# A mixture of experts inside a two-layer decoder step: two experts of 64 rows in one tile, five weight slots, token lists built on the chip

## The chip, the cores and the metric

The kernel runs on one core of one Trainium2 chip. The metric is the device time of one execution in microseconds. Three runs of the kernel before took 2119.0, 2119.52 and 2125.15 us; their median is 2119.52 us. TensorE is PE in the profile, VectorE is DVE, ScalarE is ACT, GpSimd is POOL, and SyncE, which here only issues transfers, is SP.

## What is computed

One inference step of a small decoder of two layers over 520 rows (512 prompt tokens and 8 sample tokens, width 1024, all in 32-bit floats). Layer 0 mixes tokens with an mLSTM, layer 1 with sparse attention (a query keeps its best 128 keys of the prompt). Both layers also attend to 256 memory tokens, and both end with the same hierarchical mixture of experts. Cut to what matters here:

```python
N_GROUPS, EXP_PER_GROUP, N_EXPERTS, D_EXPERT, TOP_K_EXP = 4, 8, 32, 256, 2

def hier_moe(x, wg, bg, we, be, w_up, w_gate, w_down):
    g_prob = softmax(xf @ wg + bg);  g_sel = argmax(g_prob)           # one group of 4 per row
    e_logits = (xf @ we + be)[its group]                               # 8 experts of that group
    top_p, top_i = top_k(softmax(e_logits), TOP_K_EXP)                 # 2 experts per row
    gate = one_hot(group) * (g_w * within)
    for every expert e:
        h = silu(xf @ w_gate[e]) * (xf @ w_up[e])                      # 1024 -> 256
        out = out + (h * gate[:, e]) @ w_down[e]                       # 256 -> 1024

x = LN(alpha * x + mixer(x));  x = LN(alpha * x + hier_moe(x))
```

An expert's three matrices are 1 MB each (1024 KB), so the 32 experts of a layer are 96 such transfers. A row goes through 2 experts, so a layer has 2 x 520 = 1040 (row, expert) pairs. How many rows each expert gets follows from the inputs and this routing: in layer 0 the largest counts are 116 (expert 23), 112 (expert 5), 88 (expert 1), 55 and 50, in layer 1 they are 115 (expert 25), 54, 52, 50 and 48; no expert has more than 128 rows in either layer.

## The kernel before, in words

Everything is written for the engines one by one, with semaphores between them; there is no planner, and each engine's instructions run in the order in which its function issues them. A layer is a chain of stages (token mixer, memory attention, output projection and first norm, router, experts, second norm) with a barrier of all engines between most of them (`stage_end`).

The experts' stage. After the barrier SP at once issues the weights of experts 0 to 3 into four slots of `WE` (`GRP = 4`, three transfers for each expert, `load` in `sync_experts`). Meanwhile DVE works the routing out (`dve_route`): group and experts of every row, then `route_ready`; PE counts with matmuls against triangles and ones how many rows of an expert lie ahead of each row (lines 1036 to 1043); DVE makes of that the cell of each (row, expert) pair: tile e for the first 128 rows of expert e, further tiles behind 32 for what is over. POOL zeroes a list in DRAM, scatters the row numbers into it with ten indirect transfers (`L2074`), reads it back (`L2077`), and then gathers the 128 rows of a tile with one indirect transfer each (`fetch`, `L2093`), two tiles ahead. A tile always moves 128 rows; unused places gather row 0.

One tile is one expert (`step` in `pe_experts`, `act_experts`, `dve_experts`). PE: gate and up together, eight matmuls with 128 gathered rows as the stationary and 512 columns of weights moving (`L891`); then the transposes of the next tile's rows (`turn_tokens`, `L866`); then the down projection of the tile before, four matmuls of 512 columns (`down`, `L878`); then two transposes of the hidden rows (`L900`). Each of these matmuls is two records in the trace. ACT takes silu and half the copies out of PSUM, DVE the product and the other half. SP waits for `down_done` of a tile, loads the expert that comes four later into the slot, and stores all 128 rows of the result to `expert_out` in DRAM (`put`, `L2286`). The loop runs over groups of four tiles; with no count over 128 that is 32 tiles in each layer.

At the end DVE waits for the last stores, and POOL gathers the two result rows of each of the 520 rows with ten indirect transfers (`L2107`) for the second norm, whose first DVE instruction is line 1948.

Elsewhere the change touches the prompt part of the sparse attention in layer 1. Its 32 units (8 heads, 4 blocks of queries, 128 to 512 keys) each take three matmuls into one PSUM bank (`logits`): queries by keys, the position bias, and identity by mask (-1e30 where a key is left out). DVE takes the row maximum from the bank (`L1655`), ACT the exponential (`L1244`), DVE normalises, PE transposes (`L541`), and every fourth unit multiplies values. Between them PE also works off the sample tokens' values (`sample_values`, `L774`), which SP loads page by page (`L2207`): eight matmuls with 32 stationary columns each, whose four strips write partitions 0, 32, 64 and 96 of one bank:

```python
for b in range(4):
    mm_ = T.matmul(bank[32 * b:32 * b + 32, :], PTS[:, 2 * pair + n, 32 * g:32 * g + 32], VV[:, n, b, :], ...)
```

At the start POOL also writes 4 MB of x into the spare tiles of `expert_out`, so that nothing undefined is ever read there.

Of the kernel before, what the change touches and what calls it, by code (L numbers as in the profile page):

```python
# [35 lines left out]
GRP = 4  # L36
# [4 lines left out]
       ("iota", NE), ("e8", 64), ("e84", 32), ("seln", 4 * 128), ("hsel", 8), ("e64", 8), ("tokid", NT),  # L41
       ("iota8", 8), ("h32", 4), ("e32", 8), ("quad", 8), ("own4", 8), ("b4", 4), ("pmk", 32)]
# [11 lines left out]
def constants():  # L54
# [23 lines left out]
    put("tokid", 128.0 * np.arange(NT)[None] + p)  # L78
    put("iota8", np.tile(np.arange(8)[None], (128, 1)))
# [97 lines left out]
def build(nc, a, o, scratch):  # L177

    with ExitStack() as ctx:
# [156 lines left out]
        SC = {1: SC1, 2: SC2, 3: Region(mem, ct_at + 4 * TT, ct_at + 8 * TT).take(SEQ)}  # L336
        S_T = r1t
# [28 lines left out]
        HT = mo.take(2, 128)  # L366
        OUT = mo.take(2, D)
# [5 lines left out]
        rt = {n: mo.take(NT, NE) for n in ("l2", "eq", "c", "oh1", "oh2", "l3", "both", "pos", "t")}  # L373
        rg = {n: mo.take(NT, NG) for n in ("e", "eq", "c", "oh")}
        rs = {n: mo.take(NT) for n in ("gm", "gw", "m1", "m2", "d", "e2", "w1", "mn", "g1", "g2")}
        cnt, over, incl, excl = mo.take(NE), mo.take(NE), mo.take(NE), mo.take(NE)
        et1, et2, et3 = mo.take(8, NE), mo.take(8, NE), mo.take(8)
        ngf = mo.take(2)
        r2 = {n: mo.take(2 * NT) for n in ("e", "p", "q", "ot", "t", "row", "cell")}
        ROWI = mo.take(2, NT, dtype=U32)  # L380
        CELLI = mo.take(2, NT, dtype=U32)
        TOKI = mo.take(NT, dtype=U32)
        ETI = mo.take(8, dtype=I32)
        NGI = mo.take(1, dtype=I32)
        LZ = mo.take(LW, dtype=U32)
        LST = mo.take(LW, dtype=U32)
        IDX = mo.take(GRP, dtype=U32)
# [20 lines left out]
        def stage_end(eng, name):  # L408
# [15 lines left out]
            "amax", "anorm", "lnvar", "lnstd", "lnscale", "lnx", "gained", "x_norm", "x1_out", "kix_in0", "kix_in1", "v_in0", "v_in1", "v_used", "own_ready", "kv_in0", "kv_in1", "kv_in2", "kv_in3",  # L424
            "kv_done", "wm_ready", "smask", "sqm", "lnew", "smax", "sexp", "snorm", "pnew", "pm8", "krow_out", "experts_out",
            "ohs_in", "router_in", "lnf_in", "router_lin", "router_exp", "e2_lin", "e2_exp", "route_ready",
            "table_ready", "zeroed", "scattered", "ids_in", "y_in0", "y_in1", "y_in2", "y_in3", "y_in4", "cells_ready")}
# [40 lines left out]

        SCORES = [(i, g) for i in range(1, 4) for g in range(8)]
        SCORE_STEP = 3  # L470
        VALUES_AT = {3 * b + 9: b for b in range(NB)}
        block = ctx.enter_context(nc.Block())


# [1934 lines left out]
```

## Time and profile before

| what | value |
|---|---|
| median of the three runs | 2119.52 us |
| the profiled execution | 2120.42 us |
| its span in the trace | 2118.7 us |
| mean granted TensorE clock | 0.856 of full |
| PE busy | 1754.9 us (83%) |
| weight loads on PE busy | 933.6 us (44%) |
| DVE busy | 771.7 us (36%) |
| ACT busy | 326.4 us (15%) |
| POOL busy | 290.9 us (14%) |
| read from and written to DRAM | 348.57 MB and 51.06 MB |

The profile is one execution. Busy time is a union: two matmuls that run at once in the array count once in it, while "mean ns" is that of one instruction. The profiled execution lies 1.7 us over its span and 0.9 us over the median of the runs. The span is cut below into stretches, each with the busy time of the engines, the granted clock (1.00 is 2.4 GHz, 0.50 is 1.2 GHz) and what the transfers moved.

### The profile page before, as it was taken

The numbers are of one execution on the slowest core, as the hardware profiler recorded it, in microseconds if no ns is written. First come the engines' busy times: TensorE is split into PE (matmuls) and PEld (weight loads), VectorE is DVE, ScalarE is ACT, GpSimd is POOL, SyncE is SP. The second block draws the span as 40 slices with busy tenths as digits, with TensorE's granted clock in tenths as the row PEclk, the third lists the DMA queues.
The fourth block names the chain that finished last, engine by engine and source line by source line (L and its number), as shares of the span: only waits on it lengthen the run. The fifth ranks groups of instructions, "written<-read, shape, count | busy, mean of one in ns | idle before, by whom it ended". The sixth has DMA issues, their size and how long they took to land. (4 is left out here: it accounts for less than half of the span.)

```text
span 2118.7 us, 17726 instructions
## 1 busy us (share of the span) xinstructions
PE 1754.9 (83%) x5764; PEld 933.6 (44%) x5764; DVE 771.7 (36%) x1529; ACT 326.4 (15%) x677; POOL 290.9 (14%) x354
## 2 busy tenths in 40 slices
PE   7999987882999999919978993598698299999990
PEld 4454753352444444416743461244335144444440
DVE  1330477133121111160645399733713311211216
ACT  1101242010111111120011230111111011111111
POOL 0111120022110010040000181000002210110105
PEclk9999966885999999959956895799787599999995
DMA  6131045016599999544354121055501669999953
GB/s 223 52 145 60 16 151 182 0 41 258 219 363 367 367 365 373 223 170 151 88 190 116 44 76 60 10 176 185 178 1 41 268 235 368 369 367 367 367 205 121
DMA packets 125728, 400.42 MB, mean 189 GB/s; under 512 B 27751, under 2 KB 31911, under 8 KB 101078
## 3 DMA queue, kind: packets, MB, share of 16 engines
q1 hardware_dynamic: 107678, 338.93, 45.0%
q0 software_dynamic: 17984, 60.69, 7.6%
q8 instruction: 33, 0.54, 0.1%
q14 instruction: 33, 0.27, 0.0%
HBM read 348.57 MB, written 51.06 MB: 189 GB/s over the span
## 5 line engine op out<-in xcount | busy, mean ns | idle before, releaser
L492 PE MATMUL psum<-mem 128*128 128x512 f32 (+12 forms) x2044 | 754.7, 523 | 48.0 <-DVE mem L1647 21.1
L492 PEld LDWEIGHTS psum<-mem 128*128 128x128 f32 (+7 forms) x2044 | 369.0, 196 | 388.1 <-issue 309.0
L891 PE MATMUL psum<-mem 128*128 128x512 f32 x1024 | 456.9, 598 | 2.4 <-DVE mem L1874 2.4
L891 PEld LDWEIGHTS psum<-mem 128*128 128x128 f32 x1024 | 190.2, 191 | 224.0 <-issue 224.0
L878 PE MATMUL psum<-mem 128*128 128x512 f32 x512 | 230.5, 592 | 2.3 <-DVE mem L1886 2.3
L1881 DVE TENSOR_TENSOR mem<-mem,psum 128x256 f32<-128x256 f32 x64 | 27.1, 423 | 423.1 <-ACT mem L1307 423.1
L878 PEld LDWEIGHTS psum<-mem 128*128 128x128 f32 x512 | 92.1, 190 | 94.9 <-issue 92.2
L541 PE MATMUL psum<-mem 128*128 128x128 f32 (+11 forms) x370 | 71.0, 329 | 73.3 <-DVE mem L1730 27.7
L1976 POOL TENSOR_TENSOR mem<-mem 128x1024 f32<-128x1024 f32 (+1 forms) x20 | 52.4, 2619 | 503.7 <-ACT mem L1264 503.7
L866 PE MATMUL psum<-mem 128*128 128x128 f32 x528 | 71.3, 279 | 58.8 <-DMA mem<-x,mem 58.8
L1070 ACT ACTIVATE mem<-psum 128x260 f32<-128x260 f32 (+9 forms) x131 | 58.6, 470 | 348.7 <-PE psum L492 245.7
L1870 DVE COPY mem<-psum 128x512 f32<-128x512 f32 x64 | 44.4, 693 | 182.4 <-PE psum L878 182.4
L866 PEld LDWEIGHTS psum<-mem 128*128 128x128 f32 x528 | 70.2, 192 | 89.9 <-DMA mem<-x,mem 59.0
L1374 DVE COPY mem<-psum 128x256 f32<-128x256 f32 (+7 forms) x90 | 40.9, 463 | 171.5 <-PE psum L492 157.2
L541 PEld LDWEIGHTS psum<-mem 128*128 128x128 f32 (+11 forms) x370 | 49.4, 156 | 116.2 <-DVE mem L1730 34.3
L2084 POOL COPY mem<-mem 128x1 uint32 (+1 forms) x68 | 12.6, 185 | 597.0 <-PE psum L866 592.5
L1307 ACT ACTIVATE mem<-psum 128x256 f32<-128x256 f32 x64 | 24.7, 386 | 423.4 <-PE psum L891 423.4
L485 PE MATMUL psum<-mem 128*128 128x128 f32 (+1 forms) x176 | 32.7, 349 | 66.1 <-DVE mem L1764 54.5
L1295 ACT ACTIVATE mem<-psum 128x512 f32<-128x512 f32 x64 | 38.4, 600 | 216.3 <-PE psum L878 216.3
L2093 POOL DMA_INDIRECT mem<-x,mem x66 | 63.9, 968 | 30.4 <-issue 23.7
L1566 DVE MAX8 mem<-mem 8x8 f32<-8x1025 f32 (+3 forms) x80 | 65.9, 823 | 2.6
L1567 DVE MATCH_REPLACE8 mem<-mem 8x1025 f32<-8x1025 f32 (+3 forms) x80 | 64.5, 806 | 0.0
(320 smaller groups left out, 1328.2 us busy)
## 6 DMA issues: line engine op xcount, KB each, us to landing
mem<-in_w_exp_gate SPq DMA_DIRECT2D x64, 1024.0 KB, 7.2
mem<-in_w_exp_up SPq DMA_DIRECT2D x64, 1024.0 KB, 9.6
mem<-in_w_exp_down SPq DMA_DIRECT2D x64, 1024.0 KB, 12.1
expert_out<-mem SPq DMA_DIRECT2D x64, 512.0 KB, 13.1
mem<-in_cache_k SPq DMA_DIRECT2D x64, 256.0 KB, 2.9
mem<-in_cache_v SPq DMA_DIRECT2D x64, 256.0 KB, 2.9
mem<-in_w_in_mlstm SPq DMA_DIRECT2D x5, 2048.0 KB, 8.5
mem<-in_w_in_dsa SPq DMA_DIRECT2D x5, 2048.0 KB, 9.1
```

The lines of the kernel that those rows point to most:

```text
L492: mm_ = T.matmul(bank[:rows, at:at + ncol], lhs, rhs, start=(k == 0), stop=(k == len(terms) - 1))
L541: mm_ = T.transpose(bank[:n, at:at + p], src, ident[:p, :p])
L866: mm_ = T.transpose(psum[:, 4 + half, q * 128:(q + 1) * 128], v[:, 4 * half + q, :], ident)
L878: mm_ = T.matmul(psum[:, 2 + half, :], HT[:, q, :], WE[:, j, 2, c0:c0 + 512], start=(q == 0), stop=(q == 1))
L891: mm_ = T.matmul(psum[:, j % 2, :].rearrange("p (m f) -> p m f", m=2), XET[:, j % 2, k, :], wv[:, k], start=(k == 0), stop=(k == KD - 1))
L1070: ring.free(A.activation(dst, bank, func, scale=scale), key)
L1374: ring.free(V.tensor_copy(dst, bank), key)
L1566: seq(dve, "dve", V.max(m8[:src.shape[0]] if src.shape[0] == 128 else s8[:src.shape[0]], src))
L1567: seq(dve, "dve", V.match_replace(work, m8[:src.shape[0]] if src.shape[0] == 128 else s8[:src.shape[0]], src, TAKEN))
L1870: V.tensor_copy(OUT[:, (j - 1) % 2, 512:1024], psum[:, 3, :]).then_inc(m["out_b"], 1)
L1976: P.tensor_tensor(X[:n, i], X[:n, i], gb[:n, 0], ALU.mult).then_inc(s["gained"], 1)
L2093: P.indirect_dma_start(XE[:, j % 2, :], None, xd, bass.IndirectOffsetOnAxis(ap=IDX[:, j:j + 1], axis=0)).then_inc(m["gathered%d" % (j % 2) ...
```

## The change

- **Tiles.** Experts are ranked by their count (the five whose weights are loaded blindly, 0 to 4, keep ranks 0 to 4). A layer is 17 steps written out: ranks 0 and 1, ranks 2 and 3, then ranks 4, 5 and 6 alone with 128 rows each, then twelve pairs up to ranks 29 and 30. In a pair each expert has 64 rows: rows 0 to 63 of the tile belong to one, 64 to 127 to the other. A loop follows with one pass for rank 31 and one for each further tile of an expert that has more rows than its cell. By the counts above layer 0 has one such tile (expert 1, 88 rows), so two passes, and layer 1 has one pass.
- **Slots.** Five instead of four. Gate and up have a semaphore of their own (`w_gu`), down another (`w_dn`); gate and up of the next expert of a slot are issued after `gu_done`, its down after `down_done`, and which expert that is SP reads from the ranks. To make room, gathered rows and their transposes (`XE`, `XET`) lie where the transposed activations were.
- **Lists.** Who sits in which place is worked out by DVE with one-hot products and ten matmuls (`L532` in the changed file) instead of the list in DRAM. Unused places carry a row number out of bounds, and the transfer skips them.
- **Results.** POOL scatters the result rows straight to (row, first or second expert) with one indirect transfer a step; SP then reads the 520 x 2 rows with five plain transfers.
- **Attention.** The mask's matmul is gone; DVE adds the mask as it takes the maximum, in one instruction, writes the sum to SBUF and frees the bank; ACT reads it there.
- The 4 MB written at the start are gone; the constants grow by 176 columns.

The core of the diff:

```diff
-GRP = 4
+SLOTS = 5
+FULL = 3
+STEPS = [(0, 1), (2, 3)] + [(4 + f,) for f in range(FULL)] + [(q, q + 1) for q in range(4 + FULL, NE - 1, 2)]
+NS = len(STEPS)
...
-        WE = mo.take(GRP, 3, 2 * D)
-        XE = mo.take(2, D)
-        XET = mo.take(2, KD, 128)
+        WE = mo.take(SLOTS, 3, 2 * D)
+        turned = xt_reuse.overlay()
+        XE = turned.take(2, D)
+        XET = turned.take(2, KD, 128)
...
-                product(pe, ("al", h, i), "act",
+                product(pe, ("al", h, i), "dve",
                         [(AQT[p0:p0 + 64, h // 2, i * 128:(i + 1) * 128], AKT[p0:p0 + 64, h // 2, 0:w]),
-                         (C("flip"), HK[:, h % 2, x0:x0 + w]),
-                         (ident, MASK[:, i, 0:w])], 128, w)
+                         (C("flip"), HK[:, h % 2, x0:x0 + w])], 128, w)
...
-                    V.tensor_reduce(anm[:, n:n + 1], bank[:, 0:(i + 1) * 128], AX.X, ALU.max,
-                                    negate=True).then_inc(s["amax"], 1)
+                    ins = V.tensor_tensor_reduce(ML[:, n % 2, 0:w], bank[:, 0:w], MASK[:, i, 0:w], -1.0, 3e38, ALU.add,
+                                                 ALU.min, anm[:, n:n + 1])
+                    ring.free(ins, ("al", h, i))
...
+            def strips(slots):
+                n = 128 // len(slots)
+                return [(j, slice(n * i, n * (i + 1))) for i, j in enumerate(slots)]
+
+            def gate_up(par, slots):
+                wv = [WE[:, j, 0:2, :].rearrange("p m (k f) -> p k m f", k=KD) for j, _ in strips(slots)]
+                for k in range(KD):
+                    for w, (j, rows) in zip(wv, strips(slots)):
+                        mm_ = T.matmul(psum[rows, par, :].rearrange("p (m f) -> p m f", m=2), XET[:, par, k, rows],
+                                       w[:, k], start=(k == 0), stop=(k == KD - 1))
+                mm_.then_inc(m["gu_done"], 1)
+
+            def down(slots):
                 for half in range(2):
                     for q in range(2):
                         c0 = q * D + half * 512
-                        mm_ = T.matmul(psum[:, 2 + half, :], HT[:, q, :], WE[:, j, 2, c0:c0 + 512],
-                                       start=(q == 0), stop=(q == 1))
+                        for j, rows in strips(slots):
+                            mm_ = T.matmul(psum[rows, 2 + half, :], HT[:, q, rows], WE[:, j, 2, c0:c0 + 512],
+                                           start=(q == 0), stop=(q == 1))
                 mm_.then_inc(m["down_done"], 1)
...
+            fetch(0, GETI[:, 0:1], None)
+            fetch(1, GETI[:, 1:2], None)
+            for t in range(NS):
+                if t + 2 <= NS:
+                    fetch(t % 2, GETI[:, t + 2:t + 3], t + 1)
+                put(t % 2, t, PUTI[:, t:t + 1])
...
+            for j in range(SLOTS):
+                load_gate_up(j, j)
+                load_down(j, j)
+            wait_routed(sp, l, "ranks_ready")
+            for t in range(NS):
+                sp.wait_ge(m["gu_done"], t + 1)
+                for q in STEPS[t]:
+                    if q + SLOTS < NE:
+                        load_gate_up(q % SLOTS, expert(slice(q + SLOTS, q + SLOTS + 1)))
+                if t > 0:
+                    sp.wait_ge(m["down_done"], t)
+                    for q in STEPS[t - 1]:
+                        if q + SLOTS < NE:
+                            load_down(q % SLOTS, expert(slice(q + SLOTS, q + SLOTS + 1)))
...
+            with sp.If(loops > 1):
+                with sp.Fori(1, loops) as g:
+                    sp.wait_ge(m["down_done"], g + NS)
+                    e = expert(bass.ds(g + NE - 1, 1))
+                    load_gate_up(LAST_SLOT, e)
+                    load_down(LAST_SLOT, e)
+            sp.wait_ge(s["experts_out"], l + 1)
+            for i, (t0, n) in enumerate(TILES):
+                r0 = 2 * TT * l + t0
+                v = scratch["y"][r0:r0 + n, :]
+                sp.dma_start(YG[:n, i], bass.AP(v.tensor, v.offset, [[D, n], [TT * D, 2], [1, D]])
+                             ).then_inc(s["y_in%d" % i], 16)
```

How the work stands on three engines. PE at the start of an experts' stage, before (line 866 are the tokens' transposes, 891 gate and up, 878 down, 900 the hidden rows' transposes):

```order
L866 MATMUL psum<-mem 128x128 x8
L891 MATMUL psum<-mem 128x512 x8
L866 MATMUL psum<-mem 128x128 x8
L900 MATMUL psum<-mem 128x128 x2
L891 MATMUL psum<-mem 128x512 x8
L866 MATMUL psum<-mem 128x128 x8
L878 MATMUL psum<-mem 128x512 x4
L900 MATMUL psum<-mem 128x128 x2
```

and now, with the same four in lines 902, 913, 922 and 929:

```order
L902 MATMUL psum<-mem 128x128 x8
L913 MATMUL psum<-mem 64x512 x16
L902 MATMUL psum<-mem 128x128 x8
L929 MATMUL psum<-mem 128x128 x2
L913 MATMUL psum<-mem 64x512 x16
L902 MATMUL psum<-mem 128x128 x8
L922 MATMUL psum<-mem 64x512 x8
L929 MATMUL psum<-mem 128x128 x2
L913 MATMUL psum<-mem 128x512 x8
```

The order of the four is the same; a pair has twice the matmuls of gate, up and down, each of half the rows, and one set of transposes for two experts. SP in the middle of a stage, before (one tile):

```order
L2277 ISA [waits down_done_1]
L2277 DMA mem<-in_w_exp_gate 128x2048
L2277 DMA mem<-in_w_exp_up 128x2048
L2277 DMA mem<-in_w_exp_down 128x2048
L2286 ISA [waits out_b_1,out_a_1]
L2286 DMA expert_out<-mem 128x1024
```

and now (lines 2371 gate and up, 2375 down, 2379 the read of the expert's number):

```order
L2379 TENSOR_LOAD mem [waits gu_done_1]
L2379 ISA x2
L2371 ISA
L2371 DMA mem<-in_w_exp_gate 128x2048
L2371 DMA mem<-in_w_exp_up 128x2048
...
L2379 TENSOR_LOAD mem [waits down_done_1]
L2379 ISA x2
L2375 ISA
L2375 DMA mem<-in_w_exp_down 128x2048
```

The store of the result has left SP; down's weights come behind the next step's gate and up. POOL in the middle of a stage, before:

```order
L2084 COPY mem<-mem 128x1
L2093 DMA mem<-x_1,mem 128x1024
L2084 COPY mem<-mem 128x1
L2093 DMA mem<-x_1,mem 128x1024
```

and now:

```order
L2169 DMA mem<-x_1,mem 128x1024 x3
L2178 DMA expert_out<-mem 5120x1024
L2169 DMA mem<-x_1,mem 128x1024
L2178 DMA expert_out<-mem 5120x1024
```

POOL has taken over the store, and a gather stands in its queue behind the store of an earlier step.

## Rows read from the trace of the kernel before

**Rows 1.** The page, busy time of each engine in the whole span.
```profile
PE 1754.9 (83%) x5764; PEld 933.6 (44%) x5764; DVE 771.7 (36%) x1529; ACT 326.4 (15%) x677; POOL 290.9 (14%) x354
```
**Rows 2.** Stretches: start:end, length, busy (records) of five engines, clock, transfers' share, GB/s.
```profile
565.00:885.00 320.00, 320.00 (x952) 157.97 (x952) 59.63 (x112) 44.17 (x84) 31.06 (x54) 1.00 0.96 357
480.95:906.02 425.07, 379.39 (x1136) 190.72 (x1136) 88.69 (x208) 55.48 (x102) 49.86 (x80) 0.93 0.85 317
1641.37:2066.02 424.65, 379.30 (x1136) 190.71 (x1136) 88.71 (x208) 55.48 (x102) 49.86 (x80) 0.93 0.85 318
```
**Rows 3.** Timeline (start, us, engine, line, shape, records), PE, one tile of layer 0.
```profile
885.15 7.04 PE L891 MATMUL psum<-mem 128*128 128x512 f32 x16
...
892.03 1.05 PE L866 MATMUL psum<-mem 128*128 128x128 f32 x8
...
892.91 3.60 PE L878 MATMUL psum<-mem 128*128 128x512 f32 x8
...
896.35 0.39 PE L900 MATMUL psum<-mem 128*128 128x128 f32 x2
```
**Rows 4.** Transfers by issue: times issued, KB each, median us to landing.
```profile
mem<-in_w_exp_gate SPq DMA_DIRECT2D x64, 1024.0 KB, 7.2
...
expert_out<-mem SPq DMA_DIRECT2D x64, 512.0 KB, 13.1
...
mem<-in_cache_v SPq DMA_DIRECT2D x64, 256.0 KB, 2.9
...
mem<-x,mem POOLq DMA_INDIRECT x66, 6.8
```
**Rows 5.** A stretch with the experts' weights alone under way, layer 0.
```profile
492.00:496.00 4.00, 4.00 (x27) 3.73 (x26) 0.00 (x0) 0.00 (x0) 0.00 (x0) 0.50 1.01 426
```
**Rows 6.** Timeline, start of the experts' stage of layer 0.
```profile
480.95 0.34 SPq L2277 DMA_DIRECT2D mem<-in_w_exp_gate  x1
...
490.12 0.33 DVE L1811 TENSOR_TENSOR mem<-mem 128x160 f32<-128x160 f32 x1
...
495.65 2.48 PE L1043 MATMUL psum<-mem 128*128 128x32 f32 x10
...
523.24 1.02 POOL L2093 DMA_INDIRECT mem<-x,mem  x1 [0.32 <-issue]
...
530.20 10.05 PE L891 MATMUL psum<-mem 128*128 128x512 f32 x16 [0.88 <-DVE mem L1874]
```
**Rows 7.** Timeline, end of the experts' stage of layer 0.
```profile
901.73 0.69 DVE L1870 COPY mem<-psum 128x512 f32<-128x512 f32 x1 [4.06 <-PE psum L878]
...
906.02 0.15 DVE L1941 COPY mem<-mem 128x1 f32<-128x1 f32 x1 [3.59 <-DMA expert_out<-mem]
...
913.12 1.29 DVE L1948 SCALAR_TENSOR_TENSOR mem<-mem 128x1024 f32<-128x1024 f32 x1 [6.95 <-DMA mem<-expert_out,mem]
```
**Rows 8.** Timeline, PE, four strips of 32 columns each, layer 1.
```profile
1374.76 1.93 PE L774 MATMUL psum<-mem 128*32 128x512 f32 x16
```
**Rows 9.** Groups of instructions by shape: busy us, mean ns of one | idle before.
```profile
L541 PEld LDWEIGHTS psum<-mem 128*64 128x64 f32 x64 | 9.5, 161 | 12.0 <-issue 10.5
...
L1655 DVE TENSOR_REDUCE mem<-psum 128x1 f32<-128x512 f32 x8 | 5.5, 692 | 19.0 <-PE psum L492 19.0
```
**Rows 10.** Timeline, SP and PE, sparse attention of layer 1.
```profile
1376.58 8.01 SPq L2207 DMA_DIRECT2D mem<-in_cache_v  x8
...
1393.91 3.04 PE L492 MATMUL psum<-mem 64*128 64x512 f32 x6
...
1401.10 1.13 PE L492 MATMUL psum<-mem 64*128 64x128 f32 x6
...
1411.92 1.06 PE L774 MATMUL psum<-mem 128*32 128x512 f32 x8 [3.48 <-DMA mem<-in_cache_v]
1412.91 5.41 PE L492 MATMUL psum<-mem 64*128 64x512 f32 x6
...
1463.56 1.07 PE L774 MATMUL psum<-mem 128*32 128x512 f32 x8 [3.33 <-DMA mem<-in_cache_v]
```

More of the change, by code:

```diff
@@ L432, in build, with slot_use @@
             for l in range(DEPTH)]
+        for j in range(SLOTS):
+            if j != LAST_SLOT:
+                loaded = {"w_gu%d" % j: sem("w_gu%d" % j), "w_dn%d" % j: sem("w_dn%d" % j)}
+                for m in moe:
+                    m.update(loaded)
+        def slot_use(l, q):
+            j = q % SLOTS
+            return q // SLOTS + 1 + (l * len(range(j, NE, SLOTS)) if j != LAST_SLOT else 0)
         def w_cols(w, c0):
@@ L1032, in _ @@
                 stage_end(pe, "pe")
-                pe.wait_ge(s["route_ready"], l + 1)
+                wait_routed(pe, l, "route_ready")
+                bank = ring.open(pe, (l, "count"), "dve")
+                for i, (t0, n) in enumerate(TILES):
+                    T.matmul(bank[:, 0:NE], C("ones", n), rt["both"][:n, i, :], start=(i == 0), stop=(i == NT - 1))
+                for i, (t0, n) in enumerate(TILES):
+                    mm_ = T.matmul(bank[:NE, NE:NE + 1], rt["both"][:n, i, :], C("ones", n)[:, 0:1], start=(i == 0),
+                                   stop=(i == NT - 1))
+                ring.close(mm_)
                 bank = ring.open(pe, (l, "before"), "dve")
@@ L1287, in act_experts, with put_half @@
             m = moe[l]
[L1289 to L1295 removed]
+            def put_half(par, t, before):
+                act.wait_ge(m["down_done"], t + 1)
+                if before is not None:
+                    act.wait_ge(m["put%d" % par], before)
+                A.activation(OUT[:, par, 0:512], psum[:, 2, :], ACT.Copy).then_inc(m["out_a"], 1)
@@ L1312, in act_experts @@
-            act.wait_ge(s["table_ready"], l + 1)
-            groups = act.value_load(NGI[0:1, 0:1], min_val=0, max_val=(MTILES - NE) // GRP) + NE // GRP
-            tokens(0, 1)
-            for j in range(GRP):
-                step(0, j, True)
-            with act.Fori(1, groups) as g:
-                for j in range(GRP):
-                    step(g, j, False)
-            put_half(groups, 0, False)
+                if free is not None:
+                    act.wait_ge(m["h_made"], free)
@@ L1322, in _ @@
+            loops = act.value_load(NGI[0:1, 0:1], min_val=1, max_val=LOOP_MAX)
+            with act.Fori(0, loops) as g:
+                hidden(1, g + NS, g + NS)
+                tokens(1, g + NS + 2)
+                put_half(1, g + NS, 16 * (g + NS // 2))
         @block.scalar
@@ L1818, in dve_route @@
             S(V.tensor_tensor(rs["g2"], rs["g1"], rs["e2"], ALU.mult))
+            x = ex
+            bank = ring.full(dve, (l, "count"))
+            V.tensor_copy(x["cnt"], bank[:, 0:NE])
+            ring.free(V.scalar_tensor_tensor(keyc_[:NE], bank[:NE, NE:NE + 1], 64.0, C("keyc", NE), ALU.mult, ALU.add),
+                      (l, "count"))
+            ring.read(dve, (l, "count"))
+            S(V.scalar_tensor_tensor(x["keys"], x["cnt"], 64.0, C("keyr"), ALU.mult, ALU.add))
+            S(V.tensor_scalar(x["gt"][:NE], x["keys"][:NE], keyc_[:NE], None, ALU.is_gt))
@@ new lines, in dve_route @@
+            bank = ring.full(dve, (l, "rank"))
+            V.tensor_copy(ETI[0:1, 0:NE], bank[0:1, NE:2 * NE]).then_inc(s["routed"], 1)
+            ring.free(V.tensor_copy(x["rank"], bank[:, 0:NE]), (l, "rank"))
+            ring.read(dve, (l, "rank"))
+            S(V.tensor_scalar(x["cap"], x["rank"], 4.0, None, ALU.is_ge))
+            S(V.scalar_tensor_tensor(x["cap"], x["rank"], float(3 + FULL), x["cap"], ALU.is_le, ALU.mult))
+            S(V.tensor_scalar(x["cap"], x["cap"], 64.0, 64.0, ALU.mult, ALU.add))
```

460 lines of the change are left out of this document (238 added, 222 removed).

## The prediction

> **What bounds the kernel now.** I read the busy times first, then the span cut into stretches, then the timeline of single stages. PE is busy for 1754.9 us, 83% of the span [rows 1], and the stretches show where: the experts' stage takes 425.07 us in layer 0 and 424.65 us in layer 1, two fifths of the span together [rows 2]. Within it PE never rests (320.00 of 320 us), its clock is full, and the transfers are at a share of 0.96 and 357 GB/s [rows 2]. The 952 records there are 28 tiles of 34, so a tile takes 11.43 us. The timeline of one tile adds up to that: 7.04 for gate and up, 1.05 and 0.39 for transposes, 3.60 for down, each overlapping the next a little [rows 3]. So two limits lie close together: PE sets the pace, and the transfers would take nearly as long. The reader is to see that halving PE's work alone lands on the transfers, so I need the price of both.
>
> **Transfers.** A tile moves three matrices of 1024 KB, 3.146 MB, and gathers and stores 512 KB each [rows 4]. Weights alone run at 426 GB/s [rows 5], so an expert's weights take 7.38 us. At a share of 0.96 of 11.43 us the tile keeps the transfers busy for 10.97 us; the other 3.6 us are the gather and the store of 128 rows, 0.028 us a row.
>
> **The experts' stage after the change.** PE: a pair has 32 records of gate and up and 16 of down where a tile has 16 and 8, in two strips of 64 columns. Four strips of 32 columns show what strips do: 16 records of 512 columns took 1.93 us at full clock [rows 8], 0.12 us each, where a full-width record costs 7.04/16 = 0.44 [rows 3]. Strips run at once. I therefore take two strips of 64 in the time of one, and a pair then costs PE what a tile costs now, 11.4 us. Transfers: a pair needs 14.76 us for weights and about 61 filled rows at 0.028, 1.7 us: 16.5 us. The transfers become the bound, PE waits 5 us a pair, and I add the stage up along them. Times count from the first weight transfer.
>
> 1. Until the gather. The first gather now starts at 523.24 - 480.95 = 42.3 us [rows 6]. Line 1811 ends at 490.45 in both. PE's counting behind it lasts to 498.13 [rows 6]; in the new order DVE gets its first counts after 20 of the records, 4 us. DVE then has some 45 steps between the 0.15 of a column [rows 7] and the 0.33 of 160 elements [rows 6], one of 1280 elements (an estimate by the element from line 1811, 1.4) and three of 320 (0.5 each), 14 us, and waits 2 for the ranks; ten matmuls for the lists add 20 records at 0.25 (line 1043's price [rows 6]), 5 us. That is 25 us, so the gather starts 34.9 us in. What falls away are the ten scatters, the read back and their waits.
> 2. The first gate and up starts 6.96 us behind the gather now [rows 6]; I keep that: 41.9. It runs from half clock, 10.05 us [rows 6], and SP issues the next weights at 53. The five slots were full at 37, so the transfers idle 16 us.
> 3. From 53 the transfers carry 27 experts (199.3 us) and 1040 rows (29.3): the last byte lands at 281.6. The first two steps free four slots in some 23 us, 30 us of transfers; that backlog is what the three single steps (11.4 on PE, 7.4 of transfers each) eat, so I add no more idling.
> 4. The tail. Gate and up of the last pair can start 9.8 us before the last byte (rank 31's three matrices and rank 30's down lie behind). From there 7.0, 1.05, down 3.5, 0.8 for the hidden rows and their copy, down 3.5, then the single pass 7.0 + 1.05 + 0.8 + 3.5, a copy 0.7: 19 us behind the last byte with a microsecond of latency. The store then takes 3.6 us [rows 7] plus 1 for an indirect issue: layer 1's stage ends at 306 instead of 424.65, **118 us** less.
> 5. Layer 0 has the second pass, and nothing is loaded ahead for it: after down it reads a number and issues (2), loads gate and up (4.9 and 1 to land), runs at half clock at first (10), then 2 + 1 + 4: 25 us. Stage 331, **94 us** less.
>
> **The other parts.** Reading the results: from line 1941 to line 1948 pass 7.1 us now [rows 7]; a plain transfer of 1 MB needs 0.4 + 2.5 + 1: 3.2 us less, twice, **6 us**. DVE's and POOL's norm chain behind it stays. Attention: a head's four units shed a third of the records of line 492; from 3.04 for 512 keys to 1.13 for 128 [rows 10] that is 2.6 us a head, 20 for all. But PE already waits there for the pages of values (3.48, 3.33 us [rows 10]): eight issues take 8.0 us [rows 10], landing 2.9 more [rows 4] and the hand-over one, 11.9 us, and from line 774's first record at 1374.76 [rows 8] to its last group at 1463.56 [rows 10] seven rounds pass, 12.7 us each. So the middle can give only 0.8 a round, and what is outside (11 units at 0.64, less the first three, which wait for the mask anyway) 5: **10 us** taken, bounds 0 and 20. DVE's fused add and maximum is not in the trace; a reduce of 512 takes 0.69 [rows 9], twice that if both inputs are read in turn. DVE is idle over half of that stretch, so either is hidden but for its latency. Moving the store to POOL puts a gather behind it (1.3 us): it then has 7 us of the next gate and up to land in, where a gather took 6.8 [rows 4]; a microsecond may show while PE sets the pace, none when it waits for weights. The 4 MB at the start are waited for by no one: 0. DVE's scaling of x moves into the first five steps, where DVE is idle: 0. The constants grow by 90 KB, 0.2 us on the way to the first matmul.
>
> **Sum.** 118 + 94 + 6 + 10 = 228 off the profiled 2120.4: 1892.4. The runs' median is 0.9 us lower, well inside all this; I say **1893**. The bounds of the unknown prices: if rows lie wholly beside the weights, 29 us a layer less, 1835; if a gather or a store costs 1.8 us however many rows are skipped, 18 tiles x 3.6 = 65 instead of 29, 36 us a layer more, 1965; without a gain in attention 10 more. That makes **1840 to 1980**.
>
> **Rivals.**
> - *The weight loads of strips are not hidden.* A load of 64 columns took 0.16 us [rows 9]; two between each pair of records make 0.75 of 0.43, a pair 12 + 6 + 1.4 = 19.4 us, PE is the bound again: 14 x 19.4 + 3 x 11.4 + 41.9 + 17 = 365 in layer 1, 60 more, twice: 2013. Against it: in a tile the loads stand beside the records, 0.44 each, and the four strips had eight loads in 1.93 us. The Trainium skill (TensorE: Matmul & The Clock Gate, Part 3: Packing small matmuls) says that a weight load overlaps running matmuls only when it goes to other rows of the array, which strips of columns do not; by that rule the time would be this one. The tile's own rows speak against it. Chance 0.07.
> - *Strips of 64 do not overlap at all*: 14 + 7 + 1.4 = 22.5 a pair, 14 x 22.5 + 34 + 41.9 + 17 = 408 and 433: only 9 gained with the rest of 16, about 2095. Only the width differs from the strips seen. Chance 0.08.
> - *The clock stays down* (the slower side). A wait of 3.48 us is followed by 5.41 us for what takes 3.04 [rows 10], and here PE waits 5 us in every pair. If the clock never comes back, a pair costs 23 us, above the transfers' 16.5: 14 x 23 + 3 x 23 + 41.9 + 30 = 463 and 500: 113 more, less 16, about **2217**. It decides from a pair of 16.5 us on. But a PE that takes 23 us no longer waits, and the first tile's 10.05 us show the clock back after some 6 us of work [rows 6]; a dip costs 2.4 us, and 11.4 + 2.4 still fits under 16.5. Chance 0.02.
> - *The transfers fall short of 426 GB/s* because down's weights are issued late or the buffers are too shallow. In the order SP issues, the queue holds over 15 us of work at each hand-over; at the 357 GB/s of now for the weights, 8.8 us each, it would be 38 a layer more, 1969, inside the range.
>
> **How the numbers follow.** The sum's case has 0.80, and its range holds the rivals of short transfers; the two rivals of strips have 0.15 together, the clock 0.02, and 0.03 is for what I do not see. Under 0.3% (6 us) a measurement of this kernel can hardly tell from no change. Faster by more: the sum and the strips' rivals, most of the rest, 0.95; the same 0.02; slower 0.03.
>
> **What would show it.** In layer 1 the stage should last about 306 us, with the transfers' share near 1 from 55 us into it and PE busy about 70%; a pair of gate and up (32 records) should take 7 us, the first gather start 35 us in. Two passes in layer 0, the second some 25 us. If a pair takes 12 or 14 us, a rival of strips is right; if the clock shows 0.50 throughout, the third; if the transfers' share is well under 0.9 while PE waits, my picture of the queue is wrong. A stage of 340 us with a share of 1 would mean that skipped rows are paid.

## The result, and the profile after

The changed kernel takes **1999.21 us** (median of four runs, 1996.99 to 2005.25); beside the kernel before the ratio is 0.9428, 95% interval 0.9402 to 0.9454. It is faster by 120 us where 226 were forecast, and lies outside the range of 1840 to 1980. The profiled execution took 2000.1 us, its span is 1998.1.

The page of the changed kernel: busy times, as in [rows 1], two groups of instructions (busy, mean ns | idle before, releaser), and transfers by issue, as in [rows 4].

```profile
PE 1524.5 (76%) x5522; PEld 774.8 (39%) x5522; DVE 721.4 (36%) x1467; ACT 284.9 (14%) x596; POOL 252.5 (13%) x265
...
L913 PE MATMUL psum<-mem 128*64 128x512 f32 (+1 forms) x1040 | 268.5, 604 | 11.7 <-DMA mem<-in_w_exp_up 8.9
...
L902 PE MATMUL psum<-mem 128*128 128x128 f32 x312 | 62.0, 362 | 133.1 <-DMA mem<-x,mem 133.1
...
mem<-in_w_exp_gate SPq DMA_DIRECT2D x65, 1024.0 KB, 8.2
mem<-in_w_exp_up SPq DMA_DIRECT2D x65, 1024.0 KB, 10.4
```

PE is busy 230 us less, but stands idle for 133.1 us ahead of line 902, the transposes of the tokens, and what ends that idling is the gather. Gate and up (line 913) wait only 11.7 us, 8.9 of them in the second pass of layer 0: PE hardly ever waits for weights. That is the opposite of what was forecast.

Stretches of the changed kernel, columns as in [rows 2]: pairs of layer 0, then each experts' stage from its first weight transfer to line 2000 (the counterpart of line 1941 in the kernel before).

```profile
600.00:780.00 180.00, 142.50 (x585) 52.96 (x585) 23.01 (x43) 16.45 (x31) 20.40 (x21) 0.89 0.95 368
482.47:859.99 377.52, 275.14 (x1064) 117.19 (x1064) 64.20 (x163) 34.97 (x63) 42.91 (x49) 0.84 0.76 298
1594.82:1948.38 353.56, 259.80 (x1030) 111.00 (x1030) 62.08 (x159) 33.38 (x60) 39.97 (x42) 0.85 0.80 309
```

The stages take 377.52 and 353.56 us; forecast were 331 and 306, so they are 46.5 and 47.6 us too long. That is 94 of the 106 us missed. Against [rows 2] they are 47.5 and 71.1 us shorter. The rest of the 120.6 us between the two spans: 3.0 us behind the last stage, 0.5 between the stages, and 1.5 lost ahead of the first weight transfer (which starts between 477.6 and 484.4 in the profiles of this study, whatever the edit).

One pair in the timeline of PE, to be read beside [rows 3], then in the same timeline DVE's copy and POOL's store and gather:

```profile
644.45 1.97 PE L902 MATMUL psum<-mem 128*128 128x128 f32 x8 [4.40 <-DMA mem<-x,mem]
646.35 5.46 PE L922 MATMUL psum<-mem 128*64 128x512 f32 x16
651.74 0.50 PE L929 MATMUL psum<-mem 128*128 128x128 f32 x2
652.17 7.10 PE L913 MATMUL psum<-mem 128*64 128x512 f32 x32
663.43 1.87 PE L902 MATMUL psum<-mem 128*128 128x128 f32 x8 [4.16 <-DMA mem<-x,mem]
```

```profile
651.86 0.69 DVE L1963 COPY mem<-psum 128x512 f32<-128x512 f32 x1 [4.71 <-PE psum L922]
...
653.41 1.01 POOL L2178 DMA_INDIRECT expert_out<-mem  x1 [16.90 <-DVE mem L1963]
654.73 1.01 POOL L2169 DMA_INDIRECT mem<-x,mem  x1 [0.31 <-issue]
```

These lines close a ring. From the transposes at 644.45 to the next at 663.43: 1.90 us of transposes, 5.51 of down until DVE starts, 0.69 of copy, 0.86 until POOL's store, 1.32 to the gather that stands behind it, and 8.70 until PE can use the rows: 18.98. Gate and up (7.10) are over at 659.27 and hide less than the gather needs. Nearly every step waits in this way. PE's waits between 520 and 860 (us in total, times, longest; the longest, 8.3, is the wait for the very first gather and no part of the ring):

```profile
PE psum L902 <- DMA mem<-x,mem: 65.9, 17, 8.3
```

After each of these waits the granted clock is lower (0.89 on average over the stretch of the pairs, 1.00 in [rows 2]): the transposes take 1.87 to 1.97 us and down 4.6 to 5.8, where 1.16 and 3.65 are seen at full clock, 2.4 us more in all on average over the three waits between 644 and 682. Between the pair whose gate and up start at 632.95 and the last rank at 817.58 lie ten steps, 18.5 us each. The seven steps ahead of them (526.44 to 632.95) take 106.5 us.

Landing in the stretch of the pairs (issues, KB, median us from issue to landing):

```profile
mem<-in_w_exp_up SPq DMA_DIRECT2D x20, 1024.0 KB, 10.2
mem<-in_w_exp_down SPq DMA_DIRECT2D x19, 1024.0 KB, 7.9
expert_out<-mem POOLq DMA_INDIRECT x11, 8.9
mem<-x,mem POOLq DMA_INDIRECT x10, 8.5
```

A weight matrix of 2.46 us (7.38 / 3) lands after 8 to 10: only three or four are under way at a time. The queue is shallow because slots come free late. A share of 0.95 at 368 GB/s is therefore not the sign of a bound.

Other steps answer well. The timeline of PE at the start (beside [rows 6]) and in the second pass of layer 0, then DVE's line 2000 and its first norm (beside [rows 7]):

```profile
526.44 9.12 PE L913 MATMUL psum<-mem 128*64 128x512 f32 x32 [0.88 <-DVE mem L1967]
...
537.53 7.10 PE L913 MATMUL psum<-mem 128*64 128x512 f32 x32 [0.53 <-DVE mem L1967]
...
840.36 9.21 PE L913 MATMUL psum<-mem 128*128 128x512 f32 x16 [8.94 <-DMA mem<-in_w_exp_up]
```

```profile
859.99 0.15 DVE L2000 COPY mem<-mem 128x1 f32<-128x1 f32 x1 [3.49 <-DMA expert_out<-mem]
865.28 1.29 DVE L2045 SCALAR_TENSOR_TENSOR mem<-mem 128x1024 f32<-128x1024 f32 x1 [5.14 <-DMA mem<-expert_out]
```

Gate and up of a pair, 32 records, take 7.10 us at full clock, a whole tile 7.04 [rows 3]: two strips cost what one tile costs. The first gather starts at 517.27, 34.8 us in (forecast 34.9), the first gate and up 44.0 us in (41.9), since they come 9.2 us behind the gather and not the 7.0 that step 2 kept.

### The profile page after: what moved, and what is told of

It reads as the page before. It is cut to its first block, busy times and chain, and to the rows that moved or that the text cites. A ratio compares the mean times of both kernels' runs of the same rounds, so it can differ in the third digit from the quotient of the medians.

```text
span 1998.1 us, 16624 instructions
## 1 busy us (share of the span) xinstructions
PE 1524.5 (76%) x5522; PEld 774.8 (39%) x5522; DVE 721.4 (36%) x1467; ACT 284.9 (14%) x596; POOL 252.5 (13%) x265
## 4 chain that ended last, share of the span: by engine, by line
PE 50%; DVE 19%; DMA 17%; SPq 5%; issue 5%; POOL 2%; ACT 2%; POOLq 0%; PEldq 0%; DVEq 0%; PEld 0%; ACTq 0%
PE psum L532 26%; DMA mem<-x,mem 13%; PE psum L922 8%; DVE mem L1636 4%; DVE mem L1635 3%; PE psum L902 3%; SPq L2268 2%; PE psum L913 2%; PE psum L581 2%; POOL expert_out L2178 2%; PE psum L1068 1%; DVE mem L1963 1%; DVE mem L2047 1%; PE psum L551 1%; PE psum L567 1%
## 5 line engine op out<-in xcount | busy, mean ns | idle before, releaser
L532 PE MATMUL psum<-mem 128*128 128x512 f32 (+12 forms) x2020 | 750.6, 526 | 45.1 <-DVE mem L1939 19.1
L532 PEld LDWEIGHTS psum<-mem 128*128 128x128 f32 (+7 forms) x2020 | 367.5, 199 | 382.0 <-issue 305.9
L913 PE MATMUL psum<-mem 128*64 128x512 f32 (+1 forms) x1040 | 268.5, 604 | 11.7 <-DMA mem<-in_w_exp_up 8.9
L922 PE MATMUL psum<-mem 128*64 128x512 f32 (+1 forms) x520 | 168.3, 733 | 4.2 <-DVE mem L1977 4.2
L902 PE MATMUL psum<-mem 128*128 128x128 f32 x312 | 62.0, 362 | 133.1 <-DMA mem<-x,mem 133.1
L913 PEld LDWEIGHTS psum<-mem 128*64 128x64 f32 (+1 forms) x1040 | 90.2, 144 | 165.1 <-issue 162.2
L902 PEld LDWEIGHTS psum<-mem 128*128 128x128 f32 x312 | 50.0, 207 | 164.5 <-DMA mem<-x,mem 143.1
L1973 DVE TENSOR_TENSOR mem<-mem,psum 128x256 f32<-128x256 f32 x37 | 15.7, 423 | 263.5 <-ACT mem L1375 263.5
L2178 POOL DMA_INDIRECT expert_out<-mem x37 | 37.2, 1006 | 514.0 <-DVE mem L1963 512.4
L922 PEld LDWEIGHTS psum<-mem 128*64 128x64 f32 (+1 forms) x520 | 51.0, 179 | 98.5 <-issue 96.0
L1967 DVE COPY mem<-psum 128x512 f32<-128x512 f32 x39 | 27.0, 692 | 157.6 <-PE psum L902 157.6
L1963 DVE COPY mem<-psum 128x512 f32<-128x512 f32 x37 | 25.7, 693 | 145.2 <-PE psum L922 145.2
L1635 DVE MAX8 mem<-mem 8x8 f32<-8x1025 f32 (+3 forms) x80 | 65.9, 823 | 2.7
L1652 DVE TENSOR_TENSOR mem<-mem,psum 128x1024 f32<-128x1024 f32 x32 | 38.9, 1215 | 47.8 <-DMA mem<-in_cache_k 47.0
L525 PEld LDWEIGHTS psum<-mem 128*128 128x128 f32 (+1 forms) x176 | 27.8, 207 | 70.2 <-DVE mem L1839 58.0
## 6 DMA issues: line engine op xcount, KB each, us to landing
mem<-in_w_exp_up SPq DMA_DIRECT2D x65, 1024.0 KB, 10.4
mem<-in_w_mem_kv SPq DMA_DIRECT2D x4, 2048.0 KB, 16.5
```

The costliest lines, as they stand in the source:

```text
L525: mm_ = T.transpose(bank[:, j * n:j * n + n], v[:, 4 * half + j, :], ident[:n, :n])
L532: mm_ = T.matmul(bank[:rows, at:at + ncol], lhs, rhs, start=(k == 0), stop=(k == len(terms) - 1))
L902: mm_ = T.transpose(psum[:, 4 + half, q * 128:(q + 1) * 128], v[:, 4 * half + q, :], ident)
L913: mm_ = T.matmul(psum[rows, par, :].rearrange("p (m f) -> p m f", m=2), XET[:, par, k, rows], w[:, k], start=(k == 0), stop=(k == KD - 1))
L922: mm_ = T.matmul(psum[rows, 2 + half, :], HT[:, q, rows], WE[:, j, 2, c0:c0 + 512], start=(q == 0), stop=(q == 1))
L1635: seq(dve, "dve", V.max(m8[:src.shape[0]] if src.shape[0] == 128 else s8[:src.shape[0]], src))
```

## The experiments

The changed kernel is the base, 1999.21 us, unless another is named; every ratio is to the kernel before, timed beside it. "Stages" are the times of the experts' stages of layers 0 and 1, as above.

### The gather ahead of the store

```diff
+            fetch(0, GETI[:, 2:3], 1)
             for t in range(NS):
-                if t + 2 <= NS:
-                    fetch(t % 2, GETI[:, t + 2:t + 3], t + 1)
+                if t + 3 <= NS:
+                    fetch((t + 1) % 2, GETI[:, t + 3:t + 4], t + 2)
                 put(t % 2, t, PUTI[:, t:t + 1])
```

> The gather of tile t+3 is issued ahead of the store of step t, so it no longer stands behind a store that waits for its own step's down projection; nothing else differs from the changed kernel (1999.21 us). Theory A (a loop: down, copy, store, gather behind it, tokens' transposes, down; with a landing of 8 to 11 us it sets a period of 18.5 us where weights alone would allow 16.5): the waits of line 902 for the gather go from 66 us (layer 0, 520:860) and 59 us (layer 1) to nearly nothing, pair steps come every 16.5 us, each experts' stage loses 20 to 40 us, the kernel takes 1920 to 1960 us. Rival B (the transfers are the bound as they are, at a share of 0.91 to 1.0, and the wait for the gather only stands where one for weights would): the same waits reappear for the weights, the stages keep 377.5 and 353.6 us within 10, the kernel takes 1985 to 2005 us. Rival C (the granted clock after each wait costs the time): as A only if the waits vanish altogether; if PE waits as long for weights, the halves of the clock stay and the kernel loses little, 1985 or more.

1907.9 us, ratio 0.8988 (0.8966 to 0.901), stages 330.38 and 304.87: theory A, and more than it gave (1920 to 1960, and 20 to 40 us a stage). Its stretch of the pairs, three of its gates and ups there, PE's wait ahead of them (us in total, times, longest), and its transfers:

```profile
600.00:760.00 160.00, 134.17 (x593) 52.92 (x590) 21.73 (x41) 16.35 (x32) 19.25 (x19) 0.93 0.99 409
```

```profile
702.24 8.79 PE L913 MATMUL psum<-mem 128*64 128x512 f32 x32 [3.67 <-issue]
...
718.44 8.79 PE L913 MATMUL psum<-mem 128*64 128x512 f32 x32 [2.30 <-issue]
...
734.63 7.10 PE L913 MATMUL psum<-mem 128*64 128x512 f32 x32 [2.30 <-issue]
```

```profile
PE psum L913 <- issue: 23.5, 9, 3.8
```

```profile
mem<-in_w_exp_down SPq DMA_DIRECT2D x20, 1024.0 KB, 27.4
mem<-in_w_exp_gate SPq DMA_DIRECT2D x18, 1024.0 KB, 17.6
...
mem<-x,mem POOLq DMA_INDIRECT x10, 10.1
```

The steps come every 16.2 us, and PE's waits have moved in front of gate and up, 23.5 us in nine times. The profile names no releaser for them, but the last of the pair's weights are what is missing: an `up` matrix issued at 694.31 lands 24.0 us later, at 718.3, and gate and up start at 718.44. The share is 0.99, at 409 GB/s. The weights now take 17 to 27 us to land: they queue, where before they did not. The gather lands even later, after 10.1 us, and nobody waits, since it is issued a step earlier. Of the 47.1 us won in layer 0, 24.6 come from the first seven steps (82.0 instead of 106.5) and 22 from the ten after them (162.6 instead of 184.6). Rival C falls with rival B: by it little should have been saved unless the waits vanished, but PE still waits and the clock still dips (gate and up of 8.79), now beside the transfers, and the time fell by 91 us all the same.

### Why the gather lands late

Two runs on the changed kernel's own order. In the first DVE sets every row number of a gather out of bounds:

```diff
-            V.tensor_tensor(GETI, lg, lv, ALU.add).then_inc(s["routed"], 1)
+            V.tensor_scalar(GETI, lv, NONE_AT, None, ALU.max).then_inc(s["routed"], 1)
```

> All row numbers of the gathers are out of bounds, so a gather moves nothing and PE works on zeros; order, waits, weights and stores as in the changed kernel. The experts' input rows are left out. Theory A (the landing of a gather, 8 to 11 us under the weights' traffic, is what closes the loop): the transfer lands in 2 to 3 us, line 902 no longer waits, pairs come every 15.5 to 16 us, the kernel takes 1915 to 1950 us. Rival B (transfers bound): only the rows' own share is saved, at most 15 us a layer: 1970 to 1990. Rival D (an indirect transfer costs its time however few rows it moves): landing stays at 8 us and the time within 10 us of 1999.

1979.55 us, ratio 0.9327 (0.9286 to 0.9368), stages 366.4 and 343.1. A gather of nothing lands after 7.6 us (median of 14 between 560 and 800), and line 902 still waits 2.0 to 5.9 us in thirteen steps of that stretch. Its landing, then PE's waits between 520 and 860, which were 65.9 us:

```profile
mem<-x,mem POOLq DMA_INDIRECT x14, 7.6
```

```profile
PE psum L902 <- DMA mem<-x,mem: 56.9, 15, 7.9
```

This was rival D's landing and rival B's time; my theory had named the wrong quantity. It is not the bytes of the gather that take the 8.5 us.

In the second SP loads only the first five experts' weights of a layer (`if q < 0` in place of `if q + SLOTS < NE`, and PE's counts to match):

> The changed kernel with its own order of POOL (gather behind the store), but after the first five experts SP loads no weights and PE uses what lies in the slots: 27 experts' weights of each layer are left out. It asks how long a gather takes to land when no weights are under way, and what PE alone needs for a pair. Theory A (the gather waits among the weights' packets): it lands in 2 to 4 us instead of 8, line 902 no longer waits, a pair takes 11.4 to 12 us, a stage about 245 us, the kernel 1760 to 1790 us. Rival D (an indirect transfer behind a store in its queue takes 7 us whatever else is under way): the waits stay, pairs 14 us or more, the kernel above 1820.

1833.91 us, ratio 0.8644 (0.8615 to 0.8672). Its transfers between 560 and 725, and two of its pairs:

```profile
expert_out<-mem POOLq DMA_INDIRECT x14, 3.2
mem<-x,mem POOLq DMA_INDIRECT x14, 3.4
```

```profile
644.36 7.10 PE L913 MATMUL psum<-mem 128*64 128x512 f32 x32
651.39 1.16 PE L902 MATMUL psum<-mem 128*128 128x128 f32 x8
652.48 3.65 PE L922 MATMUL psum<-mem 128*64 128x512 f32 x16
656.07 0.51 PE L929 MATMUL psum<-mem 128*128 128x128 f32 x2
656.50 7.10 PE L913 MATMUL psum<-mem 128*64 128x512 f32 x32
```

The same gather, behind the same store, lands after 3.4 us, and in the pairs PE never waits: 12.14 us a pair, with the times seen at full clock (7.10, 1.16 and 3.65). So the landing is a matter of the weights' packets under way, theory A. The time is outside what I had written for A (1760 to 1790) and above the 1820 of rival D, but D's waits and its pairs of 14 us are not there. I had added A's stage wrongly: 42 to the first gate and up, two steps of 12, three of 11.4, twelve of 12.14 and 17 at the end are 263, not 245, and layer 0 has its second pass besides; measured were 271.0 and 294.8.

The Trainium skill (DMA: Bandwidth & Descriptors, Queues, rings and completion order) says that each DMA engine takes packets in turn from the queues that have work for it. The two runs are in keeping with it: 3.4 us with no weights under way, 7.6 beside them even with nothing to carry. They do not show the order of the packets.

### Four slots, in both orders

`SLOTS = 4`, first in the changed kernel, then in the one with the gather ahead.

> Four weight slots instead of five, all else as in the changed kernel; experts 0 to 3 are loaded blindly. Theory A (the loop through the gather sets the pace of the pairs, the queue of weights is deep enough): only the start of each stage pays, one expert's weights more behind the idle stretch, 7.4 us a layer at most: 2000 to 2015 us. Rival B (the transfers set the pace and the depth of the queue decides how full they are): PE waits for weights in most pairs, 2 to 4 us each, 50 to 100 us more: 2050 to 2100.

> e1_gather_first with four weight slots. With the gather out of the way the transfers set the pace, so the number of slots should show now: the last of the blind weights lands 7.4 us earlier and the transfers idle that much longer, once a layer, 15 us in all: 1920 to 1930 us. If a queue of four also runs dry between pairs, 2 us a pair and more, 1950 or above; if the fifth slot is worth nothing here either, 1908 within 4.

1998.69 us, ratio 0.9406 (0.9385 to 0.9427), stages 373.8 and 356.8: just under theory A's range, and far from rival B's. The fifth slot gives nothing in the changed kernel. With the gather ahead 1916.87 us, ratio 0.9012 (0.8982 to 0.9043), against 1907.9 and 0.8988; the intervals overlap, but both stages are longer, 334.5 and 309.8, by 4 and 5 us. The fifth slot is worth some 9 us by the medians and the stages, 5 by the ratios, once the transfers set the pace, less than the 15 I gave it.

### The price of gathered rows

Both edits, the gather ahead and empty:

> e1_gather_first with every row number of the gathers out of bounds; the experts' input rows are left out. Here the transfers are the bound, so the price of the gathered rows must show: by the prediction's 0.028 us for a row gathered and stored, half of it for the gather, 1040 rows a layer, of which some 900 move while the transfers are the bound: 12 to 15 us a layer, 24 to 30 in all, 1878 to 1884 us. Rival (rows ride beside the weights at no cost): 1908 within 4.

1884.83 us, ratio 0.8862 (0.8841 to 0.8883), 23 us under 1907.9, a microsecond short of the expectation. The stages are 319.7 and 298.0, 10.6 and 6.8 shorter in the profiles; the profile of the kernel with the gather ahead is of its fastest run, 6 us under the median. Rows are paid for where the transfers are the bound: over 2 x 1040 rows the stages give 0.008 us for each row gathered, the medians 0.011, less than the 0.014 that half of 0.028 would be.

### The second pass of layer 0

```diff
+BLIND = [0, 2, 3, 4, 1]
...
-                load_gate_up(j, j)
-                load_down(j, j)
+                load_gate_up(j, BLIND[j])
+                load_down(j, BLIND[j])
```

with the ranks of these five in the same order.

> Base is e1_gather_first. The five experts loaded blindly are 0, 2, 3, 4 and 1 instead of 0 to 4, so that expert 1 (88 rows in layer 0) has rank 4 and a step of 128 rows, and layer 0 needs no second pass. It rests on this input's counts; what it measures is the second pass. Predicted price of that pass: 25 us (step 5 of the prediction), so 1883 us and a stage of 305 to 310 us in layer 0, layer 1 unchanged at 305. Rival (the tail behind the last weights overlaps much of it): 1890 to 1900.

1879.85 us, ratio 0.885 (0.883 to 0.887), 28 under 1907.9; stages 304.9 and 305.2. Layer 0 is 25.4 us shorter, layer 1 within 0.4 us: step 5's 25 us.

### The attention

Three runs. First the mask's matmul back in the changed kernel, with DVE's plain maximum:

> The attention part alone is undone: the mask is again a third matmul, DVE takes a plain maximum, ACT reads the bank. Theory (that part gave nothing, because the pages of the sample tokens' values pace the rounds and the fused instruction lengthens DVE's way): within 3 us of the changed kernel's 1999.2. Rival (it gave the 10 us that were forecast, and something else in the layer lost them): 2006 to 2012. A second rival (the fused sum is a loss): 1990 to 1996.

1995.27 us, ratio 0.9395 (0.9373 to 0.9416), against 0.9428 (0.9402 to 0.9454): no loss from giving the part up. The time lies a microsecond under the theory's range and in that of the second rival (the fused sum is a loss), but the intervals overlap, so nothing tells the two apart. Then, on the kernel with the gather ahead, POOL issues half of the pages of values:

```diff
-                for n in range(2):
+                for n in range(2 if u == 0 else 1):
...
+            for u in range(1, NB):
+                ring.full(pool, ("spv", u - 1))
+                for b in range(4):
+                    at = (4 * (u // 4) + b) * NPG + 2 * (u % 4) + 1
+                    n = pool.value_load(PTB[0:1, at:at + 1], min_val=0, max_val=NPOOL - 1)
+                    pool.dma_start(VV[:, 1, b, :], a["cache_v"][0, bass.ds(n, 1)]...).then_inc(s["v_in1p"], 16)
```

> Base is e1_gather_first (1907.9 us). In the sparse attention POOL issues the second half of each round's pages of values, with a semaphore of its own, so SP's chain is four issues a round (4 us) instead of eight (8.3 us). Theory (the issue chain of the pages paces the rounds at 12.3 to 12.6 us, so nothing that PE saves there can show): rounds fall to some 9.5 to 10.5 us, the waits of the values' matmuls for cache_v (15 us) go, and the kernel takes 1883 to 1895 us. Rival (PE's own chain with DVE and ACT, unit by unit, sets the rounds): within 4 us of 1908.

1890.98 us, ratio 0.8908 (0.8887 to 0.8929), 17 less. The time is as expected, the way there is not. A round took 13.5 us in the profile with the gather ahead (seven rounds, from the first to the last group of the pages' matmuls) and takes 11.5 here, not 9.5 to 10.5; and PE's waits for pages have not gone, they are 13.9 us where they were 14.9. Then the mask's matmul back in that one:

> e6_pool_pages with the mask's matmul, the plain maximum and ACT's read of the bank put back. If the pages were what hid the saved matmuls, the mask now costs what the prediction's records say, 20 us at most (2.6 a head), 8 to 20 us more than e6. If the fused instruction lengthens the way PE, DVE, ACT, DVE, PE by as much as PE saves, both are within 4 us. If it is a loss outright, e7 is faster by more than 4.

1895.64 us, ratio 0.8922 (0.8904 to 0.894): 4.7 us more, short of the 8 that were expected if the pages were what hid the matmuls.

The stretch from DVE's last mask to the first matmul of the memory stage (PE, `128*8 128x128`) took 130.9 us before. Its two ends in the timeline of the changed kernel, then with POOL's pages:

```profile
1298.45 0.43 DVE L1716 TENSOR_SCALAR mem<-mem 128x512 f32<-128x512 f32 x1
...
1431.65 0.60 PE L581 MATMUL psum<-mem 128*8 128x128 f32 x4 [0.72 <-ACTq L435]
```

```profile
1248.86 0.43 DVE L1719 TENSOR_SCALAR mem<-mem 128x512 f32<-128x512 f32 x1
...
1367.60 0.60 PE L581 MATMUL psum<-mem 128*8 128x128 f32 x4 [0.72 <-ACTq L435]
```

The same stretch, columns as in [rows 2]: the changed kernel with the mask's matmul back, and as it is; then, with the gather ahead and POOL's pages, with the matmul back and without it.

```profile
1294.99:1426.48 131.49, 116.38 (x476) 56.75 (x477) 53.18 (x145) 27.90 (x78) 0.00 (x0) 0.90 0.49 148
1298.45:1431.65 133.20, 112.97 (x418) 52.18 (x419) 53.92 (x177) 29.09 (x78) 0.00 (x0) 0.78 0.47 146
1250.47:1380.41 129.94, 115.80 (x477) 56.81 (x478) 53.33 (x145) 27.91 (x78) 15.09 (x28) 0.90 0.46 150
1248.86:1367.60 118.74, 99.72 (x418) 46.99 (x419) 53.64 (x177) 29.07 (x78) 15.37 (x28) 0.89 0.50 164
```

PE's waits for pages in the changed kernel and with POOL's pages:

```profile
PE psum L811 <- DMA mem<-in_cache_v: 15.1, 6, 3.8
```

```profile
PE psum L814 <- DMA mem<-in_cache_v: 13.9, 7, 4.4
```

With the gather ahead alone the stretch is 132.9 us, so POOL's order of gathers does not touch it. Where PE keeps its clock, in the last two rows, the mask's matmuls are 16 us of its busy time. In the changed kernel it is only 3.4 us less busy without them, because the granted clock falls from 0.90 to 0.78; the waits for pages take back another 4.7 us (15.1 against 10.4 with the matmul back). Either edit alone changes the stretch by less than 2 us, both together shorten it by 13. So how the pages are issued decides whether the saved matmuls show. Whether it does so through the chain of issues alone or through the clock, which PE loses behind its waits, no run here separates. The size is not settled either: 11 us between the profiles, one of which is of the fastest run and the other of the slowest, but 4.7 between the medians, with overlapping intervals.

### All three together

> The gather ahead of the store, half of the values' pages issued by POOL, and the blind experts 0, 2, 3, 4, 1, together. They lie in different stages, so the gains should add: from the changed kernel's 1999.2, 91 for the gather, 17 for the pages, 28 for the second pass: 1863 us. If the expert stages or the attention take part of one another's gain, 1870 to 1880.

**1865.93 us**, ratio 0.8794 (0.8768 to 0.8821): 133 us under the changed kernel, the gains add. Stages 303.3 and 305.2. The blind order rests on this input's counts; without it the two other edits stand at 1890.98.

## Why the prediction was wrong

- **The failed step** is "Moving the store to POOL puts a gather behind it (1.3 us): it then has 7 us of the next gate and up to land in, where a gather took 6.8 [rows 4]; a microsecond may show while PE sets the pace, none when it waits for weights." Each half failed. The gather does not start with gate and up: it starts when the copy (0.7), the hand-over (0.9) and the store (1.3) are done, 2.6 us behind gate and up's start. And it does not land in 6.8 but in 8.7. So PE waits 2.6 + 8.7 - 7.1 = 4.2 us a step, and the dip of the clock that follows adds 2.4. Had I added the links, even the 6.8 of [rows 4] would have left 2.3 us of waiting in every step.
- "None when it waits for weights" was the worse half. It took the two waits as rivals, of which the longer hides the other. But they lie in one ring: while PE waits for rows, no slot comes free, SP issues nothing, and the transfers lose time that they can't win back. So the backlog that step 3 counts on never formed in the single steps. Reordering POOL's queue took 47.1 and 48.7 us off the two stages in the profiles, which had been 94 us too long, and 91 off the median.
- **Steps 1 to 4** come out without that ring: 304.87 us with the gather ahead, 306 forecast; **step 5** too, 330.38 against 331, and the second pass by itself 25.4 against 25. That it is so close is partly luck: the first gate and up start 2 us late, and a pair by the transfers takes 16.2 us instead of 16.5, some 4 us less over twelve pairs. A pair on PE costs 12.14 us, not 11.4, and more where the clock dips, which the transfers hide: PE is busy 81% of that stage, not about 70%.
- **The range.** Its lower bound works out at 1835, and 1840 was written; the time missed the upper one, 1980, by 19 us.
- **The strips.** 32 records in 7.10 us refute both rivals (12 and 14 us). A record lasts 591 ns (median) in the strips as in the whole tile, and two of them stand side by side in the strips; the loads of line 913 (144 ns on average over its 1040) show nowhere in the pair's time. The Trainium skill (TensorE: Matmul & The Clock Gate, Part 3: Packing small matmuls) says that a load overlaps matmuls under way only when it goes to other rows of the array; the trace does not agree, and the measurement decides.
- **Attention** was sized at 10 and gave nothing that the runs tell from 0. The prediction had the 12.7 us rounds of the pages and counted 0.8 a round and 5 outside. The rounds stayed at 12.6, and the parts outside grew from 42.1 to 44.8 us: the granted clock of the stretch fell from 0.91 to 0.78, and the prediction gave the clock no term there. That the pages hide the gain is shown by the four stretches above; their own waits are the smaller part of it.
- **Reading the results**: 5.3 us instead of 7.1 from line 2000 to the norm in layer 0, 1.8 saved instead of 3.2; behind the last stage, to the end of the program, 3.0 are saved.
- **The transfers short of 426 GB/s** were given 1969: the mechanism named (weights issued late) is what happened, but for a cause that the prediction had set aside. The sign it named for a wrong picture of the queue, a share well under 0.9 while PE waits, did not show in the pairs: the share was 0.95.

## What to carry to other kernels

Before a transfer is put behind another in an engine's queue, follow the whole ring from the work that its data feeds back to what lets it be issued, and add every link, hand-overs included; where the ring is longer than the step, it sets the pace whatever else is "the bound". A landing time is read with the traffic beside it, and a landing much longer than the bytes need says how deep the queue is: weights that land in 8 us while they should queue for 25 mean that the transfers are starved, even at a share of 0.95. Work taken off an engine that meets a fixed chain of issues in each round can come back as waiting or as a lower clock; shorten the chain first.

## What the runs showed of the hardware

- An indirect transfer of 128 places landed after 3.4 us (median) with no weights under way, 8.5 to 10.1 beside them, and after 7.6 beside them even if every place is out of bounds.
- DVE's addition with a running minimum, one input in PSUM and one in SBUF, took 0.69 us for 512 columns, as long as the plain reduce [rows 9]; the second input cost nothing more. The read of the accumulator behind it took another 0.08.
- After waits of 4.1 to 4.4 us for the gather the transposes of a step took 1.87 to 1.97 us, without one 1.16; a whole stretch went from a granted clock of 0.90 to 0.78 when PE's matmuls in it became fewer and its waits longer.
- With POOL issuing pages whose numbers it reads itself, its issues followed each other every 1.15 us; SP's did every 1.0 [rows 10].
